# First stage of a hybrid block: low parts between the scalings, first key products ahead of the barrier

## The diff under test

The second half of the tokens is squared and scaled between the first half's high and low parts. Weight block 0 is loaded after the fourth tile of tokens, and ScalarE rounds it after the first half's root; block 1 is rounded between the halves. The transposes go through six banks (0, 1, 2, 3, 5, 7). Bank 4 takes the first half of the tokens of the first key product, 24 matmuls, four of whose eight steps stand ahead of the second half's transposes and four between them; the mix stage computes only the second half of that product. The rows for the bias (`ext`) are filled after the first half's last low part.

```diff
--- before.py
+++ after.py
@@ -349,18 +349,19 @@
         x_in = [e.sem(f"x_in{i}") for i in range(NT)]
         par_in, rel_in, squared, ms_made, sd_made, rs_made, x_normed, transposed, hi_made, lo_made, ext_made = e.sem(
             "par_in", "rel_in", "squared", "ms_made", "sd_made", "rs_made", "x_normed", "transposed", "hi_made", "lo_made", "ext_made")
-        bank = lambda kt: e.ps[kt % 8]
+        free_banks = (0, 1, 2, 3, 5, 7)
+        bank = lambda g, kt: e.ps[free_banks[(g * KT + kt) % len(free_banks)]]
         cols = lambda g: slice(g * HALF, (g + 1) * HALF)
         block = ctx.enter_context(nc.Block())
 
         @block.sync
         def _(sp):
             for i in range(NT):
+                if i == 4:
+                    sp.dma_start(e.w_raw[:, 0], d["wblocks"][0]).then_inc(e.w_in[0], 16)
                 sp.dma_start(xb[:, i], d["x_win"][i * P:(i + 1) * P, :]).then_inc(x_in[i], 16)
             sp.dma_start(ext[:, 511:511 + REL], d["rel_rev"]).then_inc(rel_in, 16)
-
-            for b in range(SPLITS):
-                sp.dma_start(e.w_raw[:, b], d["wblocks"][b]).then_inc(e.w_in[b], 16)
+            sp.dma_start(e.w_raw[:, 1], d["wblocks"][1]).then_inc(e.w_in[1], 16)
 
             sp.wait_ge(ext_made, 2)
             sp.dma_start(e.ext_d, ext[:]).then_inc(e.ext_out, 16)
@@ -373,25 +374,41 @@
             nc.scalar.preload_act_table_set(SQRT_SET)
             act.dma_start(e.par[:], d["params"]).then_inc(par_in, 16)
             act.dma_start(e.consts[:], d["consts"]).then_inc(e.const_in, 16)
-            for g in range(2):
-                for i in range(4 * g, 4 * g + 4):
-
-                    act.wait_ge(x_in[i], 16)
-                    if i:
-                        act.wait_ge(squared, i)
-                    nc.scalar.activation(junk[:], xb[:, i], ACT.Square, accum_out=st[:, 0, i:i + 1]).then_inc(squared, 1)
+            def square(i):
+                act.wait_ge(x_in[i], 16)
+                if i:
+                    act.wait_ge(squared, i)
+                nc.scalar.activation(junk[:], xb[:, i], ACT.Square, accum_out=st[:, 0, i:i + 1]).then_inc(squared, 1)
+
+            def root(g):
                 act.wait_ge(ms_made, g + 1)
                 nc.scalar.activation(st[:, 1, 4 * g:4 * g + 4], st[:, 0, 4 * g:4 * g + 4], ACT.Sqrt).then_inc(sd_made, 1)
-            act.wait_ge(par_in, 16)
-            for g in range(2):
-                for kt in range(KT):
+
+            def high(g, kts):
+                for kt in kts:
                     act.wait_ge(transposed, g * KT + kt + 1)
                     gain = e.par[:, Q_PRE + kt:Q_PRE + kt + 1]
-                    nc.scalar.activation(e.hi[:, kt, cols(g)], bank(kt), ACT.Copy, scale=gain).then_inc(hi_made, 1)
-
-            for b in range(SPLITS):
+                    nc.scalar.activation(e.hi[:, kt, cols(g)], bank(g, kt), ACT.Copy, scale=gain).then_inc(hi_made, 1)
+
+            def high_of_block(b):
                 act.wait_ge(e.w_in[b], 16)
                 nc.scalar.activation(e.w_hi[:, b], e.w_raw[:, b], ACT.Copy).then_inc(e.w_high, 1)
+
+            for i in range(4):
+                square(i)
+            root(0)
+            high_of_block(0)
+            square(4)
+            square(5)
+            act.wait_ge(par_in, 16)
+            high(0, range(3))
+            square(6)
+            high(0, range(3, 5))
+            square(7)
+            root(1)
+            high(0, range(5, KT))
+            high_of_block(1)
+            high(1, range(KT))
 
         @block.vector
         def _(vec):
@@ -404,17 +421,21 @@
                 for i in range(4 * g, 4 * g + 4):
                     nc.vector.tensor_scalar(xb[:, i], xb[:, i], st[:, 0, i:i + 1], None, ALU.mult).then_inc(x_normed, 1)
 
+            def low(g, kts):
+                for kt in kts:
+                    vec.wait_ge(hi_made, g * KT + kt + 1)
+                    nc.vector.scalar_tensor_tensor(out=e.lo[:, kt, cols(g)], in0=bank(g, kt), scalar=e.par[:, Q_PRE + kt:Q_PRE + kt + 1],
+                                                   in1=e.hi[:, kt, cols(g)].bitcast(F32), op0=ALU.mult, op1=ALU.subtract).then_inc(lo_made, 1)
+
             scales(0)
+            vec.wait_ge(par_in, 16)
+            low(0, range(5))
+            scales(1)
+            low(0, range(5, KT))
             vec.wait_ge(rel_in, 16)
             nc.vector.tensor_copy(ext[:, 0:511], ext[:, 511:512].broadcast_to([2 * PAIRS, 511])).then_inc(ext_made, 1)
             nc.vector.memset(ext[:, 511 + REL:EXT], 0.0).then_inc(ext_made, 1)
-            scales(1)
-            vec.wait_ge(par_in, 16)
-            for g in range(2):
-                for kt in range(KT):
-                    vec.wait_ge(hi_made, g * KT + kt + 1)
-                    nc.vector.scalar_tensor_tensor(out=e.lo[:, kt, cols(g)], in0=bank(kt), scalar=e.par[:, Q_PRE + kt:Q_PRE + kt + 1],
-                                                   in1=e.hi[:, kt, cols(g)].bitcast(F32), op0=ALU.mult, op1=ALU.subtract).then_inc(lo_made, 1)
+            low(1, range(KT))
 
         @block.gpsimd
         def _(pool):
@@ -425,16 +446,32 @@
 
         @block.tensor
         def _(pe):
+            def transpose_rows(g, kt):
+                n = g * KT + kt
+                if n >= len(free_banks):
+                    pe.wait_ge(lo_made, n - len(free_banks) + 1)
+                for t in range(4):
+                    last = nc.tensor.transpose(bank(g, kt)[:, t * P:(t + 1) * P], xb[:, 4 * g + t, kt * P:(kt + 1) * P], e.ident)
+                last.then_inc(transposed, 1)
+
+            def first_keys(kt):
+                pe.wait_ge(lo_made, kt + 1)
+                nc.tensor.matmul(e.ps[4], e.w_hi[:, 0, kt], e.hi[:, kt, cols(0)], start=kt == 0, stop=False)
+                nc.tensor.matmul(e.ps[4], e.w_hi[:, 0, kt], e.lo[:, kt, cols(0)], start=False, stop=False)
+                nc.tensor.matmul(e.ps[4], e.w_lo[:, 0, kt], e.hi[:, kt, cols(0)], start=False, stop=kt == KT - 1)
+
             pe.wait_ge(e.const_in, 16)
-            for g in range(2):
-                pe.wait_ge(x_normed, 4 * g + 4)
-                for kt in range(KT):
-                    if g:
-
-                        pe.wait_ge(lo_made, kt + 1)
-                    for t in range(4):
-                        last = nc.tensor.transpose(bank(kt)[:, t * P:(t + 1) * P], xb[:, 4 * g + t, kt * P:(kt + 1) * P], e.ident)
-                    last.then_inc(transposed, 1)
+            pe.wait_ge(x_normed, 4)
+            for kt in range(KT):
+                transpose_rows(0, kt)
+            pe.wait_ge(e.w_low, 1)
+            for kt in range(4):
+                first_keys(kt)
+            pe.wait_ge(x_normed, 8)
+            for kt in range(KT):
+                transpose_rows(1, kt)
+                if kt % 2:
+                    first_keys(4 + kt // 2)
 
 
 
@@ -745,12 +782,12 @@
             if kts[0] == 0:
                 pe.wait_ge(w_lo, n + 1)
             for kt in kts:
-                for b, cols in enumerate(spans):
+                for b, cols in spans:
                     to = banks[b][:, 0:cols.stop - cols.start]
                     mm(to, whi[:, s, kt], e.hi[:, kt, cols], start=kt == 0, stop=False)
                     mm(to, whi[:, s, kt], e.lo[:, kt, cols], start=False, stop=False)
                     last = mm(to, wlo[:, s, kt], e.hi[:, kt, cols], start=False, stop=kt == KT - 1)
-                    if kt == KT - 1 and (len(places) > 1 or b == len(spans) - 1):
+                    if kt == KT - 1 and (len(places) > 1 or b == spans[-1][0]):
                         last.then_inc(filled[places[b] if len(places) > 1 else places[0]], 1)
 
         of_rows = [(c, j, h) for first in (0, 1) for c in range(NT) for j, h in ((0, first), (1, 1 - first))]
@@ -814,7 +851,10 @@
                 n = KT // PARTS[product]
                 spans = {"k": hs, "v": hs}
                 recent = [slice(SEQ - BAND, SEQ - BAND // 2), slice(SEQ - BAND // 2, SEQ)]
-                project(product, i, range(n * part, n * part + n), spans.get(product, recent))
+                spans = list(enumerate(spans.get(product, recent)))
+                if product == "k" and i == 0:
+                    spans = spans[1:]
+                project(product, i, range(n * part, n * part + n), spans)
             elif name in ("r", "aq", "l1", "l2"):
                 pe.wait_ge(own_made, 1)
                 w = loaded(pe, name, i)
@@ -823,7 +863,7 @@
                     last = mm(banks[0][:, tokens], w[:, kt], e.h_own[:, kt, tokens], start=kt == 0, stop=kt == KT - 1)
                 last.then_inc(done, 1)
             elif name == "l0":
-                project(name, i, range(KT), hs)
+                project(name, i, range(KT), list(enumerate(hs)))
             elif name in ("mT0", "mT1"):
                 pe.wait_ge(m_xn, 2)
                 for k in range(4):
```

## What the kernel has to compute

```python
def rms_norm(x, gain):
    xf = x.astype(jnp.float32)
    y = xf * lax.rsqrt(jnp.mean(xf * xf, axis=-1, keepdims=True) + NORM_EPS)
    return (y * gain.astype(jnp.float32)).astype(x.dtype)
...
h = rms_norm(x, g_pre_mix[l])
proj = h @ w_in[l]
p_rwkv, q, k, v, z_ga, z_gb = jnp.split(proj, split_at, axis=-1)
y_a = rwkv7_time_mix(p_rwkv, ...)
y_b = chunk_attention(q, k, v, rel_bias[l])
```

## Where the time went without the edit

| | before |
|---|---|
| time, median of 3 (us) | 920.87 (918.85 to 924.34) |
| profiled execution: time, span of its slowest core (us) | 919.48, 917.7 |
| spans of the eight cores (us) | 907.5 to 917.7 |
| PE, DVE, ACT, POOL busy (share of the span) | 92%, 64%, 49%, 13% |
| mix stage's first matmul starts (us) | 36.02 |

### Its profile

One profiled execution on the slowest core, in us unless ns is written; L12 is line 12 of the kernel. 1 busy time (PEld: TensorE's weight loads), 2 busy tenths in 40 slices (PEclk: granted clock), 3 DMA queues, 4 the chain that ended last, 5 costly groups with the idle time before them and its releaser, 6 DMA issues. The chain is left out here.

```text
span 917.7 us, 20072 instructions; the slowest of 8 cores (907.5 to 917.7 us)
## 1 busy us (share of the span) xinstructions
PE 845.4 (92%) x8518; PEld 671.7 (73%) x8518; DVE 590.3 (64%) x1142; ACT 452.4 (49%) x670; POOL 118.1 (13%) x55
## 2 busy tenths in 40 slices
PE   2699999999999999999999999998878789799987
PEld 2478879769769769768868868845545767499965
DVE  2515687577577678578578578455644574388876
ACT  5435463454455346256356356343232365387764
POOL 0322312112111211311311311100410000000000
PEclk9799999999999999999999999999887788788878
DMA  8322222212112212212211210399624872389993
GB/s 255 126 70 85 88 66 88 69 42 87 64 55 82 77 55 82 77 55 81 76 57 59 71 53 26 108 321 310 186 68 148 250 218 76 126 259 320 333 324 110
DMA packets 38232, 117.04 MB, mean 128 GB/s; under 512 B 4064, under 2 KB 5232, under 8 KB 38144
## 3 DMA queue, kind: packets, MB, share of 16 engines
q1 hardware_dynamic: 32368, 103.69, 35.1%
q10 hardware_dynamic: 5776, 12.07, 4.2%
HBM read 115.17 MB, written 5.82 MB: 132 GB/s over the span
## 5 line engine op out<-in xcount | busy, mean ns | idle before, releaser
L750 PE MATMUL banks<-act_hi,w_hi 128*128 128x512 f32 (+1 forms) x528 | 204.6, 388 | 7.3 <-PEq L344 6.8
L752 PE MATMUL banks<-act_hi,w_lo 128*128 128x512 f32 (+1 forms) x528 | 187.3, 355 | 0.0
L751 PE MATMUL banks<-act_lo,w_hi 128*128 128x512 f32 (+1 forms) x528 | 186.6, 353 | 0.0
L200 DVE TENSOR_TENSOR unit_lo<-ring,unit_hi 128x704 fp32r<-128x704 f32 (+1 forms) x114 | 116.5, 1037 | 44.3 <-ACT unit_hi L192 42.5
L192 ACT ACTIVATE unit_hi<-ring 128x704 fp32r<-128x704 f32 (+1 forms) x114 | 103.0, 910 | 65.4 <-PE banks L212 48.4
L687 POOL TENSOR_TENSOR w_lo<-w_raw,w_hi 128x1024 fp32r<-128x1024 f32 x31 | 74.5, 2402 | 428.9 <-ACT w_hi L1007 428.9
L750 PEld LDWEIGHTS banks<-act_hi,w_hi 128*128 128x128 f32 x528 | 99.7, 189 | 36.6 <-issue 16.0
L752 PEld LDWEIGHTS banks<-act_hi,w_lo 128*128 128x128 f32 x528 | 99.7, 189 | 11.9
L751 PEld LDWEIGHTS banks<-act_lo,w_hi 128*128 128x128 f32 x528 | 100.1, 190 | 9.9 <-issue 1.9
L1379 DVE TENSOR_TENSOR lane_products<-a_lanes,inverse_lanes 128x126 f32<-128x126 f32 (+22 forms) x248 | 80.3, 324 | 5.4
L1258 DVE SCALAR_TENSOR_TENSOR state<-banks,chunk_decay,chunk_add 128x64 f32<-128x64 f32 x112 | 31.7, 283 | 70.5 <-PE banks L779 70.5
(11 more groups left out here) (294 smaller groups left out, 1541.1 us busy)
## 6 DMA issues: line engine op xcount, KB each, us to landing
ring<-in_units SPq DMA_DIRECT2D x54, 512.0 KB, 6.6
w_raw<-in_wblocks SPq DMA_DIRECT2D x51, 512.0 KB, 3.7
ring<-in_ffn_units SPq DMA_DIRECT2D x64, 352.0 KB, 6.6
ring<-in_mix_units SPq DMA_DIRECT2D x14, 512.0 KB, 10.8
bias_scratch<-ext_scratch SPq DMA_DIRECT2D x8, 640.0 KB
bias<-bias_scratch ACTq DMA_DIRECT2D x8, 640.0 KB, 4.0
x_tok<-in_x_win SPq DMA_DIRECT2D x8, 512.0 KB, 10.8
b_ring<-in_mix_units SPq DMA_DIRECT2D x8, 512.0 KB, 12.5
```

Source lines behind the costliest of these rows:

```text
L200: e.nc.vector.tensor_tensor(e.u_wlo[k % SPLIT_RING][:, part], e.ring[:, u % RING, part], e.u_whi[k % SPLIT_RING][:, part].bitcast(F32), AL ...
L750: mm(to, whi[:, s, kt], e.hi[:, kt, cols], start=kt == 0, stop=False)
L751: mm(to, whi[:, s, kt], e.lo[:, kt, cols], start=False, stop=False)
L752: last = mm(to, wlo[:, s, kt], e.hi[:, kt, cols], start=False, stop=kt == KT - 1)
```

## Expected

Before the mix stage, a chain of VectorE's scaling and low parts and GpSimd's second weight block was taken as the bound, not TensorE. Terms: -5.2 - 2.4 + 2.7 = -4.9 us, giving 915.8 us, range 911.5 to 919.5.

## Timing with the edit

The kernel needs nearly the same time, 0.39% less.

| | before | after |
|---|---|---|
| time, median of 13 runs (us) | 920.95 | 917.77 |
| ratio of after to before, 95% interval | | 0.9961 (0.9946 to 0.9976) |
| profiled execution: time, span of its slowest core (us) | 919.48, 917.7 | 915.21, 913.4 |
| mix stage's first matmul, core 2 (us) | 36.02 | 39.08 |

The kernel got faster by 0.39% (3.6 us of 920.95); the interval is 2.2 to 5.0 us. The medians are over all executions, and the ratio leaves out those in which half of the chip, or all of it, ran visibly longer at a lower granted clock, so the ratio is not the quotient of the medians.

A forecast was written before the change was run, and what follows sets the result against it.

The forecast's parts named there:

- Their worth, 7.6 us foreseen: Mix stage: 24 key matmuls moved out save 5.2 us at full clock, plus 2.4 us lost to half clock before.
- The first stage, +2.7 us foreseen: First stage: TensorE pauses about 4 us before 27.2, half clock follows, and the end comes near 38.7 us, +2.7 us.
- +0.4 us were foreseen: First stage at full clock: second scaling ends at about 27.2 us, the stage at about 36.4, against 36.02 before.
- 2.3 were foreseen: First stage: half clock after TensorE's pause puts the end near 38.7 us instead of about 36.4.
- The late bias copy, foreseen only as the way to a loss: Bias copy goes out at about 33, not 22.05; ScalarE and next weight block queue until about 48; time near 922 us.
- the estimate had 13 us for the transfer: Bias copy: runs at 50 GB/s for 13 us, with ScalarE and the next weight block queued behind it.
- the block's turn near 54 us: Mix stage: if the value block's low part misses this turn by 6 us, the time ends near 922 us.
- the rivals: Strongest way to no gain or loss: late bias copy, near 922 us; chances: within 0.5% 0.38, slower 0.07.
- a clock kept up in the first stage: First stage: without half clock after TensorE's pause, the whole change would be about -7.4 us.

## Afterwards

### Why the prediction was right in its total, and which terms were not

The prediction said 915.8 us, about 5 us faster; measured were 917.77 us and a ratio of 0.9961 (0.9946 to 0.9976), 3.6 us faster. Direction and range held, the gain was put too high by about 1.5 us, and the steps on the first stage and on the bias copy were off. That the first stage still came within 1 us of its forecast is luck in part: a cost that was not foreseen took the place of one that mostly did not come.

**Main cause.** 24 matmuls of the first key product run in the first stage, beside ScalarE's and VectorE's work, instead of in the mix stage, where TensorE has almost no gaps. With only these matmuls put back, the new order kept, the ratio was 1.0016 (0.9982 to 1.0050) against 0.9961 (0.9946 to 0.9976), and the first stage was as long as with them, 25.4 us from the fourth of ScalarE's squares, the one that ends the wait for the first half's tiles, to the mix stage. They cost nothing where they now are.

**Their worth, 7.6 us foreseen, was right.** From the mix stage's start until ScalarE takes `l0`, the product after the keys, the mean of the eight cores fell from 24.24 to 16.71 us, by 7.5. Of this 24 matmuls at 0.228 us (from one start to the next, at full clock) are 5.5 us, where 5.2 were foreseen. The other 2.0 us are the clock, where 2.4 were foreseen: before, on core 2, the first 12 matmuls ran at 1.2 GHz after a pause of 6.8 us; after, the clock was 1.00 on every core from 36 to 42 us. In a run of the kernel before with idle transposes in that pause, the three cores at 1.00 in these 6 us needed 22.1 us for all of the keys and `l0`, 2.1 less than 24.24.

**The first stage, +2.7 us foreseen, was +1.6 to +1.8 us, and for another reason.** The prediction had TensorE pause 4 us ahead of the second half's transposes and its clock fall there. The pause was shorter, from 29.7 to 31.0 us on core 2, because the first key products themselves ran that long, and five of eight cores, with pauses of 0.9 to 1.4 us, stayed at 1.00 from 24 to 36 us. On the other three, with 2.0 to 2.4 us, the clock did fall for a while (0.86): two of them needed 26.3 and 26.6 us from the fourth square to the mix stage, the five 25.1 us. With the key matmuls taken out of this place the pause was 3.7 to 4.9 us, and the clock fell on all eight (0.72 to 0.86), so that much of the reasoning held; it was the length of the pause that was misjudged. The larger part is a term that the prediction did not have, VectorE's scaling. The four scalings of the first half took 4.84 us and not 2.74 on seven of eight cores; on core 2 one of the four alone took 2.84 us, as long as GpSimd's subtraction on the weight block that was moved beside it. On the eighth core, which rounded the block later, GpSimd's work began at 17.33 us, as the last scaling ran, and the four took 2.74 us. With GpSimd made to wait for them they took 2.74 us on all cores, and the stage 2.0 us less. On six cores of that run the clock stayed at 1.00 as well, and the stage took 23.0 us, against 23.6 before the change. So the new order alone cost nothing, where +0.4 us were foreseen; the fallen clock cost 1.2 to 1.5 us on three cores, 0.5 in the mean, where 2.3 were foreseen; and the scaling cost 2.1 us on seven cores, 1.8 in the mean, where nothing was. The Trainium skill, SBUF — State Buffer, section "Who interferes with whom", says that a VectorE instruction in a two-port mode, which `tensor_scalar` can use, and a GpSimd instruction take a shared pair of ports for their whole length, and the other fully blocks. The trace agrees: one scaling is longer by 2.1 us, and the other three keep their 0.75 us; on the eighth core it was GpSimd's instruction that was longer, 2.74 us against 2.36 when it was made to wait for the scalings.

The delay reached the end of the stage because VectorE now sets it: after the second scaling three low parts, the bias rows and eight more low parts follow each other, the last eight in 5.28 us without a gap, and ended at 38.76 us on core 2.

**The late bias copy, foreseen only as the way to a loss, cost 1.9 us.** The first pair's bias is skewed by a DRAM copy whose source rows VectorE fills. They are now filled after the first half's last low part, and the copy went out at 34.2 us in the mean and not at 22.5. From its issue until the queue behind it went on it took 16.8 us, where the estimate had 13 us for the transfer, and ended at 51 us, not 48. Two things stood behind it, as the prediction had said. ScalarE issues the load of the bias in order and stood before it for 12.4 us on core 2. And the value block itself, loaded by the queue that had carried the copy, landed only about 2 us after the copy had ended: once ScalarE was free, it still waited 0.3 to 0.4 us for the block on all eight cores. The wait that ended last was thus the block's landing and not ScalarE's stand, so by these rows letting ScalarE go on alone would hardly have helped. The block was rounded late, its low part was late, and TensorE waited 0.4 to 2.9 us, in the mean 1.6, on all eight cores; from `l0` to the values it took 15.30 us and not 13.43. With the rows filled early TensorE's wait was gone and the 13.43 us were back. The prediction put the block's turn near 54 us and counted on it being ready; the turn came at 55 us in the mean, but the low part only at 54.8 to 58.4, in the mean 56.6. Each estimate was off by some microseconds, and the slack was smaller than these errors. This term should have stood in the sum with about 2 us and not only among the rivals.

**The sum.** -7.5 for the matmuls and the clock, +1.6 for the first stage (the fourth square came 0.2 us earlier in the profiled execution; from it on it is +1.8), +1.9 for the late bias: -4.0 us at the values in the mean, -3.4 on the latest core, and the kernel's time moved by 3.6 us. The four other kernels agree within their intervals of about 3 us to either side: with the key matmuls put back the values were taken 0.8 us later than before the change, with the bias rows filled early 5.7 us earlier, with GpSimd made to wait 5.1 us earlier, and with idle transposes in the kernel before 0.5 us earlier, in the mean of the cores; their ratios stand for +1.5, -6.9, -5.8 and +0.8 us. All four were timed on one chip, on which the changed kernel itself was not run. The prediction's own terms for a clock kept up in the first stage add up to -7.2 us and not to the -7.4 that it gives; its forecast doesn't use them.

**Left open.** How much of the 2.0 us of clock reaches the kernel's time by itself. Idle transposes put in the pause of the kernel before ended 2.6 us ahead of the mix stage, left the clock at 1.00 there on three of eight cores, brought 1.2 us up to `l0`, and left the time at a ratio of 1.0009 (0.9979 to 1.0040). Why the value block landed late is argued from the times: it was issued while the copy was under way, and no run parted its landing from ScalarE's wait. Nor was it tried whether the two repairs, the early bias and the later GpSimd, add up.

### What to carry to other kernels

Work moved into another engine's pause is worth its full length where it came from, plus the clock that the filled pause keeps, as long as another engine sets the end of the stage that takes it in. Then look at what the new order pushes back: a side transfer whose waiting engine had 12 us to spare went out 12 us later, a weight block loaded behind it landed late with it, and the cost of 1.9 us was a quarter of the 7.5 us that the move was worth. And before GpSimd's work is moved beside VectorE's, look which VectorE operations stand there: beside a scaling it cost 2.1 us.

### What the runs showed of the hardware

- The skewing copy (640 KB in DRAM, two heads) moved about 50 GB/s with the transfer engines' share at 0.13 while nothing else was under way, and where it was late it took 16.8 to 17.0 us in the mean from its issue until ScalarE could go on. The Trainium skill, DMA: Bandwidth & Descriptors, section "Why a DMA increments its semaphore by 16 and not by 1", says that the number of engines that share a transfer follows from its slowest dimension; here that is 2, and 0.13 is 2 of 16, so the trace agrees. Weight blocks issued while it was under way took 12.4 to 14.9 us to land, and 5.7 to 9.9 us where it had ended or nearly so.
- TensorE's clock went to half about 2 us into a pause of 6.8 us and stayed at 1.00 through pauses of 0.9 to 1.4 us on five cores of the changed kernel; on the three with 2.0 to 2.4 us it fell for a while. Filler that was meant to bridge the long pause ended 2.6 us ahead of the mix stage on seven cores, and five of eight cores stood at 0.72 to 0.78 between 36 and 42 us.
- A VectorE scaling of 128x1024 f32 took 2.84 us and not 0.75 on core 2 when GpSimd's subtraction of the same size started beside it; where GpSimd was held back, four of them took 2.74 us and not 4.84.
